# A two-layer hybrid encoder step: the softmax scale moved into the queries, and the sink made a column of scores

**Trace summary.** The page is one execution under the profiler, slowest core; times in us unless marked ns, Lnnn a source line. Parts: engine busy times, 40 slices in busy tenths (PEclk is TensorE's granted clock), DMA queues, the critical chain, the costliest instruction groups (busy, mean ns, idle before and its releaser), DMA issues. The chain is left out here.

```text
span 1680.3 us, 33063 instructions
## 1 busy us (share of the span) xinstructions
PE 1579.9 (94%) x14582; PEld 1494.3 (89%) x14582; DVE 925.7 (55%) x1474; ACT 495.2 (29%) x836; POOL 639.6 (38%) x313
## 2 busy tenths in 40 slices
PE   6899998799999999999888999988999999999996
PEld 6789776599999999999887897867999999999995
DVE  6765477456536171654576646764473544527553
ACT  6521333432111111133444313334311111111332
POOL 3235111054444343455532531111644444444652
PEclk9899999899999999999999999998999999999998
DMA  5111010122222232232321111101222222222221
GB/s 194 58 39 40 27 51 26 44 80 85 88 89 89 88 89 89 88 89 76 93 76 51 39 40 35 43 27 56 89 87 88 86 89 85 89 86 88 89 87 66
DMA packets 43806, 122.63 MB, mean 73 GB/s; under 512 B 10960, under 2 KB 13776, under 8 KB 43536
## 3 DMA queue, kind: packets, MB, share of 16 engines
q1 hardware_dynamic: 43520, 118.74, 22.9%
q10 hardware_dynamic: 144, 1.78, 0.3%
HBM read 116.75 MB, written 3.76 MB: 72 GB/s over the span
## 5 line engine op out<-in xcount | busy, mean ns | idle before, releaser
L1330 PE MATMUL psum_p<-hidden,w_high 128*128 128x272 f32 x5952 | 1003.0, 290 | 17.9 <-POOL w_rest L559 7.9
L1330 PEld LDWEIGHTS psum_p<-hidden,w_high 128*128 128x128 f32 x5952 | 846.7, 189 | 23.7 <-POOL w_rest L559 14.5
L559 POOL TENSOR_TENSOR w_rest<-raw,w_high 128x1024 fp32r<-128x1024 f32 x210 | 512.6, 2441 | 910.2 <-ACT w_high L642 910.2
L1330 PE MATMUL psum_p<-hidden,w_rest 128*128 128x272 f32 x2976 | 616.9, 288 | 0.0
L1330 PEld LDWEIGHTS psum_p<-hidden,w_rest 128*128 128x128 f32 x2976 | 467.2, 189 | 0.0
L642 ACT ACTIVATE w_high<-raw 128x1024 fp32r<-128x1024 f32 x210 | 222.5, 1060 | 823.1 <-PE psum_p L1330 791.7
L1167 DVE TENSOR_TENSOR x<-psum_p,x 128x544 f32<-128x544 f32 x80 | 58.0, 725 | 281.1 <-PE psum_p L1330 281.1
L914 DVE CAST hidden<-rope 128x544 fp32r<-128x544 f32 x64 | 157.3, 2457 | 2.2
L909 DVE SCALAR_TENSOR_TENSOR hidden<-x,parameters,hidden 128x544 fp32r<-128x544 f32 x48 | 90.7, 1889 | 44.4 <-ACT hidden L659 44.2
L1180 DVE SCALAR_TENSOR_TENSOR rope_in<-psum_p,rms 128x544 f32<-128x544 f32 x64 | 46.4, 725 | 109.0 <-PE psum_p L1330 100.4
L571 POOL TENSOR_TENSOR x_squares_summed<-x_squares_summed,x_squared 128x544 f32<-128x544 f32 x43 | 72.6, 1689 | 53.2 <-ACT x_squared L665 47.1
(11 more groups left out here) (251 smaller groups left out, 1434.4 us busy)
## 6 DMA issues: line engine op xcount, KB each, us to landing
raw<-w_units SPq DMA_DIRECT2D x210, 512.0 KB, 3.5
x<-x_t SPq DMA_DIRECT2D x8, 272.0 KB, 6.4
y_t<-y SPq DMA_DIRECT2D x8, 272.0 KB, 2.1
constants<-consts ACTq DMA_DIRECT2D x1, 1737.5 KB, 9.1
ple_in<-p_t SPq DMA_DIRECT2D x2, 544.0 KB, 5.2
w_kv<-w_kv SPq DMA_DIRECT2D x2, 256.0 KB, 5.3
ckv_p<-mla_c SPq DMA_DIRECT2D x2, 256.0 KB, 2.7
mla_c<-ckv_cache SPq DMA_DIRECT2D x2, 128.0 KB, 5.1
```

The costliest lines, as they stand in the source:

```text
L559: mark(pool.tensor_tensor(wlo[:, s, :], raw[:, ring(l, u, RAW), :], whi[:, s, :].bitcast(F32), ALU.subtract), lo_done)
L1330: ins = pe.matmul(pp[:, 2 * b + h, 0:HALF], w[:, s, cols(k)], rhs[:, k, part, h * HALF:(h + 1) * HALF], start=(n == 0 and z == 0), stop=(n ...
```

**Timings so far.**

| what | value |
|---|---|
| median of 3 runs | 1681.04 us (1680.88 to 1682.52) |
| profiled execution, its own time | 1682.13 us |
| its span in the profile | 1680.3 us |
| busy: TensorE, VectorE, ScalarE, GpSimd | 1579.9, 925.7, 495.2, 639.6 us |
| tasks of the first layer, about | 197 to 320 us |
| tasks of the second layer, about | 1055 to 1151 us |
| granted TensorE clock, 290 to 300 us | 0.83 |
| granted TensorE clock, 1090 to 1100 and 1100 to 1110 us | 0.94, 0.89 |
| product of two operands out of PSUM, 128x544: TENSOR_TENSOR L1167, SCALAR_TENSOR_TENSOR L1180 | 725 ns, 725 ns |
| scaling of the probabilities (L1146), shortest, median, longest | 254, 321, 1983 ns |

**Task.**

```python
def sink_attention(q, k, v, sinks, valid):
    s = jnp.einsum('bnqgrd,bnkgd->bngrqk', q, k).astype(jnp.float32) * (d ** -0.5)
    ...
    m = jnp.maximum(jnp.max(s, axis=-1, keepdims=True), sink)
    e = jnp.exp(s - m)
    probs = e / (jnp.sum(e, axis=-1, keepdims=True) + jnp.exp(sink - m))
    return jnp.einsum('bngrqk,bnkgd->bnqgrd', probs.astype(v.dtype), v)

def mla_attention(q_n, q_p, k_n, k_pe, v, mask):
    s = (jnp.einsum('bqhd,bkhd->bhqk', q_n, k_n)
         + jnp.einsum('bqhr,bkr->bhqk', q_p, k_pe)).astype(jnp.float32) * MLA_SCALE
    ...
    probs = jax.nn.softmax(s, axis=-1).astype(v.dtype)
    return jnp.einsum('bhqk,bkhd->bqhd', probs, v)
```

**Change tried.** The queries are multiplied by minus the softmax scale as they leave PSUM: a product of two operands becomes one with a scalar as well. The scores in PSUM are then negative and scaled, so that the minimum of a row, taken straight out of the reduction, is the bias of the exponential, whose scale is -1. In the window tasks the scores end at column 192 of their PSUM bank, and column 192 itself holds minus the sink. It is written in the first two and the last two of the window tasks of a layer and stays for those between. The reduction and the sum of the exponential take it in with the scores. The small instructions for the bias (L1131, L1133), for the exponential of the sink (L726) and for adding it to the sum (L1143) are gone.

```diff
-MASKED = -1.0e30
+MASKED = 1.0e30
+SINK_AT = 3 * C
...
+        def scored(t):
+
+            kind, i, _ = TASKS[t]
+            rows, _, keys = task_shape(kind, i)
+            cols = slice(SINK_AT - keys, SINK_AT + 1) if kind == "swa" else slice(0, keys)
+            return pt[0:rows, 2 + t % 2, cols]
...
             def exp_scores(l, t):
...
+                s_ = scored(t)
                 act.wait_ge(*smax.at(l, t + 1))
-                cols = small[0:rows, t % 3, :]
-                if kind == "swa":
-                    sink = par[0:rows, R_SINK + h + (2 if i == NCH - 1 else 0):][:, 0:1]
-                    act.activation(cols[:, 3:4], sink, ACT.Exp, bias=cols[:, 1:2])
-                mark(act.activation(prob[0:rows, t % 3, 0:keys], pt[0:rows, 2 + t % 2, 0:keys], ACT.Exp, bias=cols[:, 1:2],
-                                    scale=SCALE_SWA if kind == "swa" else SCALE_MLA, accum_out=cols[:, 2:3]), sexp)
+                cols = small[0:s_.shape[0], t % 3, :]
+                mark(act.activation(prob[0:s_.shape[0], t % 3, 0:s_.shape[1]], s_, ACT.Exp, bias=cols[:, 0:1], scale=-1.0,
+                                    accum_out=cols[:, 1:2]), sexp)
...
-            def evacuate(l, u, pieces):
+            def evacuate(l, u, pieces, scale=None):
...
-                    ins = dve.tensor_tensor(two(dst) if n == TOK else dst, src, two(r) if n == TOK else r, ALU.mult)
+                    out, r = (two(dst), two(r)) if n == TOK else (dst, r)
+                    ins = (dve.tensor_tensor(out, src, r, ALU.mult) if scale is None else
+                           dve.scalar_tensor_tensor(out, src, scale, r, ALU.mult, ALU.mult))
...
                 elif u in (U_SQA, U_SQB, U_QR, U_SK):
-                    evacuate(l, u, plain(xr[:]))
+                    evacuate(l, u, plain(xr[:]), {U_SK: None, U_QR: -SCALE_MLA}.get(u, -SCALE_SWA))
...
-                    dve.tensor_tensor(two(qc[0:C, q, :]), psum_of(l, u)[0:C], two(rms[0:C, :]), ALU.mult)
...
+                    dve.scalar_tensor_tensor(two(qc[0:C, q, :]), psum_of(l, u)[0:C], -SCALE_MLA, two(rms[0:C, :]),
+                                             ALU.mult, ALU.mult)
...
             def score_max(l, t):
...
                 dve.wait_ge(*score.at(l, t + 1))
+                if kind == "swa" and i in (0, NCH - 1):
+                    step(dve.tensor_copy(pt[0:rows, 2 + t % 2, SINK_AT:SINK_AT + 1],
+                                         neg_sink[0:rows, h + (2 if i else 0):][:, 0:1]), l)
                 if kind == "mla" and i < SEQ // P:
                     step(dve.memset(pt[0:C, 2 + t % 2, keys - C:keys], MASKED), l)
-                step(dve.tensor_reduce(cols[:, 0:1], s_, AX_X, ALU.max), l)
-                if kind == "swa":
-                    sink = neg_sink[0:rows, h + (2 if i == NCH - 1 else 0):][:, 0:1]
-                    mark(dve.tensor_scalar(cols[:, 1:2], cols[:, 0:1], -SCALE_SWA, sink, ALU.mult, ALU.min), smax)
-                else:
-                    mark(dve.tensor_scalar(cols[:, 1:2], cols[:, 0:1], -SCALE_MLA, None, ALU.mult), smax)
+                mark(dve.tensor_reduce(small[0:rows, t % 3, 0:1], scored(t), AX_X, ALU.min), smax)
...
             def scale_probs(l, t):
...
-                den = cols[:, 2:3]
-                if kind == "swa":
-                    step(dve.tensor_tensor(cols[:, 4:5], cols[:, 2:3], cols[:, 3:4], ALU.add), l)
-                    den = cols[:, 4:5]
-                step(dve.reciprocal(cols[:, 5:6], den), l)
-                mark(dve.tensor_scalar(prob[0:rows, t % 3, 0:keys], prob[0:rows, t % 3, 0:keys], cols[:, 5:6], None,
+                step(dve.reciprocal(cols[:, 2:3], cols[:, 1:2]), l)
+                mark(dve.tensor_scalar(prob[0:rows, t % 3, 0:keys], prob[0:rows, t % 3, 0:keys], cols[:, 2:3], None,
                                        ALU.mult), pnorm)
...
             def scores(l, t):
...
-                dst = pt[0:rows, 2 + t % 2, 0:keys]
+                dst = scored(t)[:, 0:keys]
```

More of the change, by code:

```diff
@@ L364, in build @@
         act_step = signal("act_step", 12)
-        dve_step = signal("dve_step", 270)
+        dve_step = signal("dve_step", 0)
         pad_done = signal("pad_done", 1)
@@ L718, in exp_scores @@
             def exp_scores(l, t):
-                kind, i, h = TASKS[t]
-                rows, _, keys = task_shape(kind, i)
+                s_ = scored(t)
                 act.wait_ge(*smax.at(l, t + 1))
-                cols = small[0:rows, t % 3, :]
-                if kind == "swa":
-                    sink = par[0:rows, R_SINK + h + (2 if i == NCH - 1 else 0):][:, 0:1]
-                    act.activation(cols[:, 3:4], sink, ACT.Exp, bias=cols[:, 1:2])
-                mark(act.activation(prob[0:rows, t % 3, 0:keys], pt[0:rows, 2 + t % 2, 0:keys], ACT.Exp, bias=cols[:, 1:2],
-                                    scale=SCALE_SWA if kind == "swa" else SCALE_MLA, accum_out=cols[:, 2:3]), sexp)
+                cols = small[0:s_.shape[0], t % 3, :]
+                mark(act.activation(prob[0:s_.shape[0], t % 3, 0:s_.shape[1]], s_, ACT.Exp, bias=cols[:, 0:1], scale=-1.0,
+                                    accum_out=cols[:, 1:2]), sexp)
             def copy_probs(l, t):
@@ L1004, in in_tile @@
                     dve.wait_ge(*proj.at(l, u + 1))
-                    dve.tensor_tensor(two(qc[0:C, q, :]), psum_of(l, u)[0:C], two(rms[0:C, :]), ALU.mult)
-                    link(dve, dve.tensor_tensor(two(qc[0:C, q + 1, :]), psum_of(l, u)[C:P], two(rms[C:P, :]), ALU.mult),
-                         freed, l)
+                    dve.scalar_tensor_tensor(two(qc[0:C, q, :]), psum_of(l, u)[0:C], -SCALE_MLA, two(rms[0:C, :]),
+                                             ALU.mult, ALU.mult)
+                    link(dve, dve.scalar_tensor_tensor(two(qc[0:C, q + 1, :]), psum_of(l, u)[C:P], -SCALE_MLA,
+                                                       two(rms[C:P, :]), ALU.mult, ALU.mult), freed, l)
                 elif u in (U_CX0, U_CX1):
@@ L1122, in score_max @@
                 rows, _, keys = task_shape(kind, i)
-                cols = small[0:rows, t % 3, :]
-                s_ = pt[0:rows, 2 + t % 2, 0:keys]
                 dve.wait_ge(*score.at(l, t + 1))
+                if kind == "swa" and i in (0, NCH - 1):
+                    step(dve.tensor_copy(pt[0:rows, 2 + t % 2, SINK_AT:SINK_AT + 1],
+                                         neg_sink[0:rows, h + (2 if i else 0):][:, 0:1]), l)
                 if kind == "mla" and i < SEQ // P:
                     step(dve.memset(pt[0:C, 2 + t % 2, keys - C:keys], MASKED), l)
-                step(dve.tensor_reduce(cols[:, 0:1], s_, AX_X, ALU.max), l)
-                if kind == "swa":
-                    sink = neg_sink[0:rows, h + (2 if i == NCH - 1 else 0):][:, 0:1]
-                    mark(dve.tensor_scalar(cols[:, 1:2], cols[:, 0:1], -SCALE_SWA, sink, ALU.mult, ALU.min), smax)
-                else:
-                    mark(dve.tensor_scalar(cols[:, 1:2], cols[:, 0:1], -SCALE_MLA, None, ALU.mult), smax)
+                mark(dve.tensor_reduce(small[0:rows, t % 3, 0:1], scored(t), AX_X, ALU.min), smax)
             def scale_probs(l, t):
@@ L1640, in build @@
         wrong = {s.sem.name: (s.made, s.per) for s in every
-                 if s.made and s.made != DEPTH * s.per}
+                 if s.per and s.made and s.made != DEPTH * s.per}
         assert not wrong, wrong
```

**Forecast.** TensorE was taken to bound the attention stage, though not fully. Waits 4.4 us plus clock and backlog 1.5 us, minus 0.4 us, made about 5.5 us of gain: 1675.5 us expected, between 1669.5 and 1680.5 us.

**Outcome.** Run time stayed within half a per cent, down by 0.41%.

The changed kernel takes 1675.74 us (median of 5 runs, 1673.22 to 1679.18) against 1681.04 us for the kernel before. The medians differ by 5.3 us, or 0.32%. The ratio estimated from the runs, which is not the quotient of the medians, is 0.9959 with a 95% interval of 0.9944 to 0.9974: 0.41%, or 6.9 us (4.4 to 9.4 us).

What follows compares the result with a forecast made beforehand.

Steps and rivals of the forecast that it cites:

- The stage and what bounds it: Attention stage, 38 tasks per layer: TensorE bounds it, but not fully; its waits before turning the probabilities total 24.3 us.
- The chain of the latent tasks: Scores, reduction, column instruction, exponential, copy: a latent task loses 0.153 us; each wait gives 0.15 to 0.5 us.
- the waits: TensorE ahead of L1500, both layers: 22 waits, most in the latent part, say 0.2 us each on average, giving 4.4 us.
- backlog of VectorE: VectorE's queue: shorter waits should spare some backlog and part of the clock's fall, together another 1.5 us.
- The window tasks: Each window task's chain loses 0.214 and 0.294 us; VectorE's queue loses another 0.150 us per window task.
- a term that the forecast set aside: L1143's 2.3 us, coinciding with a GpSimd subtraction: said not to go, no gain counted.
- The stall that was said not to go: L1143's longest instruction, 2.3 us, coincides with a GpSimd subtraction; without L1143 the scaling, at 1983 ns itself, likely meets it.
- The clock: Granted 0.83 in 290 to 300 us, 0.89 in 1100 to 1110 us: partly spared, 1.5 us together with VectorE's backlog.
- Costs of the change: Evacuations with a scalar cost nothing (725 ns both forms); eight sink copies, 0.15 us each, show under 0.5 us.

**Why the prediction was right, and where it was right by other means.**

What was forecast is 1675.5 us, 5.5 us less than before; measured were 1675.74 us, 5.3 us less by the medians. The main cause is in three parts. They make up the 7.5 us by which the two attention stages shrank in the profiled executions, read at TensorE's turning instructions. First, in the window tasks the stall of VectorE behind GpSimd's subtraction now falls on the last instruction of its chain: 2.8 us. Second, in the latent tasks one instruction less stands between the scores and the turned probabilities: 2.3 us. Third, the granted clock of TensorE is no longer at half in two stretches: 2.3 us. Outside the stages the profiled execution lost 1.2 us, which leaves 6.3 us between the spans.

- **The stage and what bounds it: right.** TensorE bounds the attention stage and was said to gain only where it waits before turning the probabilities. The stage shrank by 7.5 us in the profile. The forecast counted 22 waits of 24.3 us in all, in windows that cut off one wait of each layer (1.2 and 0.9 us). Over the whole stages they were 24 waits of 26.2 us before, and 22 of 22.2 us after.
- **The chain of the latent tasks: right.** One instruction of 0.153 us between the reduction and the exponential was put at 0.15 us or more for each wait that is reached. From reduction to exponential the trace shows 0.19 us less, and a wait of 0.99 us became 0.80. This came at 13 of the waits, less 0.16 us at another, 2.3 us in all. With a like instruction put back there the latent tasks of a layer took 62.3 us at a steady clock, and 61.4 us in the same layer without it. The same instruction behind the scaling, with VectorE as busy, left them at 61.5 us, so it was latency and not VectorE's load; of the backlog of VectorE that the forecast hoped to spare, nothing shows.
- **The window tasks: the size was near, the mechanism was wrong.** They were charged with 0.214 us of VectorE's and 0.294 us of ScalarE's time on the chain. With ScalarE's exponential of the sink put back alone they took 59.6 us per layer, as in the changed kernel, and the whole kernel 1675.34 us: that instruction was worth nothing. With a column instruction put back behind the reduction they also took 59.6 us. The 1.4 us per layer that TensorE gained came from a term that the forecast set aside.
- **The stall that was said not to go: it did not go, but its move was worth time.** The forecast said that VectorE's 2.3 us stall behind GpSimd's subtraction would move from the addition to the scaling, and priced that at nothing. It moved, in five of five places of each layer. But before, reciprocal and scaling still followed the stall, and TensorE started 0.63 us after GpSimd had ended; now it starts after 0.17 us. TensorE waits behind three of the five, two directly and one by way of the first latent task, and gains 0.44 or 0.45 us at each; behind the other two it had other work and gained 0.1 us in all. With a two-operand instruction alone put back, three of the five stalls fell on it again, and TensorE lost 0.9 us of its 1.4 us per layer. With only the latent tasks changed it lost all of it. The Trainium skill's SBUF — State Buffer, section "Who interferes with whom", says that a VectorE instruction with two SBUF inputs, or one in a two-port mode, and a GpSimd instruction that reads SBUF exclude each other for the whole instruction. The trace agrees: the addition and the scaling were held for 1.5 to 2.5 us before and after the change, while the reciprocal, with one operand of one column, never took more than 167 ns in any kernel.
- **The clock: right in sign, too small.** The forecast gave clock and backlog together 1.5 us. In the profiled executions TensorE's clock was 0.57 in 296 to 300 us and 0.50 in 1099 to 1102 us before, and full at those places after; TensorE's turns came 1.5 and 0.8 us closer together there. The latent tasks say the same. With their instruction kept, the window tasks changed and a steady clock they took 62.3 us; with the 0.44 us that the window tasks' last stall costs at the first latent turn they would have taken 62.7 us, and they took 64.24 and 63.48 us before. The Trainium skill's TensorE: Matmul & The Clock Gate, section "Part 1: The HAM clock gate", has two states, 1.2 GHz when TensorE has been idle and 2.4 GHz when it has been busy; the 0.50 and the 1.00 here are those two.
- **The clock moves the totals more than the parts do.** Over all experiments' runs, the runs beside them and those of the changed kernel, a straight line through span and mean clock, with an offset of its own for every kernel and chip, gives 1.6 us for 0.001 of mean clock. The halves of the change are the kernels with only the window tasks and with only the latent tasks changed. At equal clock (0.980) it puts the kernel before at 1680.4 us beside the halves and 1679.8 us on the other chip, the changed one at 1675.4, the one with only the window tasks changed at 1677.4 and the one with only the latent tasks changed at 1679.1 us. Each of these is uncertain by 0.4 to 0.8 us. The halves then give 3.0 and 1.3 us and the whole 4.4 to 5.0, which is additive within that, and near the 5.1 us that the stalls and the chain make in the trace. By the medians the halves gave 1.4 and 1.2 us, because their mean clocks were 0.978 and 0.979 and that of the changed kernel 0.981. Put back on the chain, one instruction of 0.15 us cost 8.0 us against the same one off the chain, with mean clocks of 0.977 and 0.980; at equal clock it is 1.4 us.
- **What agreed by luck.** In the trace the waits gave 5.1 us where 4.4 were forecast, over half of it by a move that was priced at nothing, the clock gave 2.3 us where 1.5 were forecast with the backlog, and 1.2 us were lost outside the stages. The timed difference of 5.3 us has an interval of about 4.4 to 9.4 us by the ratio. The agreement within 0.3 us is therefore better than the reasoning was.
- **Costs of the change: right.** The copies of the sink took 154 ns each, four per layer, and evacuations of the queries with a scalar 716 to 726 ns, the same as without. VectorE's busy time fell by 16.4 us and ScalarE's by 6.3, where 19 and 10.6 us were forecast.

What stays open: why the changed kernel keeps the clock up more often than its halves do. The low stretches came twice in one layer and not at all in the other for the same instructions, and ahead of one of them TensorE waited 1.44 us where it waits 1.43 us without one after the change. This suggests that the moment at which TensorE's waits fall matters beside their length; no run fixed that moment, so this is not shown.

**What to carry to other kernels.**

Look at what is still to be done behind a stall that ends with another engine: moving the stall onto the last instruction of a chain took 0.45 us off each wait of TensorE, though the longest instruction in the profile does not shrink. Of small instructions on two engines, count those that the bounding engine waits for; here 0.15 us between the reduction and the exponential mattered in the latent tasks, 0.29 us on ScalarE in the window tasks did not, and neither did 0.15 us behind the scaling. Count gains at the starts of the bounding engine's instructions: between those of another engine, part of the window tasks' gain looked like the latent tasks'. Where the granted clock differs from run to run, compare the mean clock of the runs too: by the medians the halves of this change gave 1.4 and 1.2 us, at equal clock 3.0 and 1.3.

**What the hardware showed beyond the forecast.**

- For the same kernel the span follows the mean granted clock of the run: with the column behind the scaling 1672.3 to 1676.1 us at 0.982, 1679.4 to 1680.7 us at 0.977 to 0.979.
- A start that differs by 0.25 us (0.09 us after GpSimd's subtraction or 0.16 us before it) decides whether a one-column addition on VectorE takes 2.30 or 0.15 us.
- ScalarE's one-column exponential takes 294 ns but delays the instruction behind it by 0.21 us.
